# A delta stage that transposes raw activations and applies the norm's reciprocal root to its results

## The edit

`NORMED` of the delta stage becomes 0: raw x is transposed, two quarters early as in the other late stages, the third after the last product, the fourth inside piece 0. DVE's two `norm` instructions go. The reciprocal root enters at three kinds of results:

- chunks with tokens on partitions: `take` scales by `stat` (the same instruction with another scale);
- b and a: in the gate arithmetic on DVE (one multiply and two fused operations in place of a copy and an add);
- convolved channels: tokens lie on the free axis there, so a row is needed that holds the root of each token on every partition. DVE multiplies the identity by the roots (`rstd_diag`), PE multiplies ones by it (`spread_rstd`), DVE copies the row from PSUM (`rstd_row`), and `scale_channels(i)` on DVE writes each chunk times the row to `ct`, two instructions of 128x512. `take_channels(i)` on ACT now reads `ct` and has four instructions instead of six.

`product_ba`, `turn_ba`, `sum_decays` and `decay_differences` stand later among PE's columns, and ACT waits for the roots before it splits its first piece.

```diff
-NORMED = {"ffn": 0, "pool_attn": 0, "delta_ret": 1, "dil_diff": 0}
+NORMED = {"ffn": 0, "pool_attn": 0, "delta_ret": 0, "dil_diff": 0}
...
                 def take_channels(i):
 
-                    j = CONV_CHUNKS[i]
-                    act.wait_ge(used, n0 + 2 * j + 2)
+                    act.wait_ge(M["ct_scaled"], i + 1)
                     if i == 2:
                         act.wait_ge(M["conv_ready"], 1)
                         act.wait_ge(M["co_turned"], 1)
-                    b0 = 2 * (j % 2)
-                    for b in range(2):
-                        nc.scalar.activation(ct[i % 2][:, 2 * b:2 * b + 2, 3:259], psum3(b0 + b, 2), ACT.Copy)
                     for c in range(4):
-                        ins = nc.scalar.activation(co[i % 2][:, c, :], psum3(b0 + c // 2, 2)[:, c % 2, :], ACT.Copy,
+                        ins = nc.scalar.activation(co[i % 2][:, c, :], ct[i % 2][:, c, 3:259], ACT.Copy,
                                                    scale=G["conv"][:, (4 * i + c) * 4 + 3:(4 * i + c) * 4 + 4])
                     ins.then_inc(M["ct_ready"], 1)
...
                 act.wait_ge(params_in, params_at(k))
                 nc.scalar.activation(ba_hi[:, :], G["ba"], ACT.Copy).then_inc(M["ba_hi"], 1)
+                act.wait_ge(rstd_ready, TT * (k + 1))
...
+                def scale_channels(i):
+
+                    j = CONV_CHUNKS[i]
+                    dve.wait_ge(used, n0 + 2 * j + 2)
+                    row = G["rstd_row"].unsqueeze(1).broadcast_to([P, 2, SEQ])
+                    for b in range(2):
+                        ins = nc.vector.tensor_tensor(ct[i % 2][:, 2 * b:2 * b + 2, 3:259], psum3(2 * (j % 2) + b, 2), row, ALU.mult)
+                    ins.then_inc(M["ct_scaled"], 1)
...
+                dve.wait_ge(rstd_ready, TT * (k + 1))
+                for tt in range(TT):
+                    ins = nc.vector.tensor_scalar(G["rstd_diag"][:, tt * P:(tt + 1) * P], ident[:, :], stat[:, 2, tt:tt + 1], None, ALU.mult)
+                ins.then_inc(M["rstd_diag"], 1)
                 dve.wait_ge(M["ba_t_done"], 1)
...
                     if p == 1:
                         dve.wait_ge(M["sums_done"], 1)
                         nc.vector.tensor_copy(gc, bank[5][:, 0:8]).then_inc(M["gcum_copied"], 1)
+                        dve.wait_ge(M["rstd_row_done"], 1)
+                        nc.vector.tensor_copy(G["rstd_row"], bank[4][:, 256:512]).then_inc(M["rstd_row_ready"], 1)
+                        dve.wait_ge(M["rstd_row_ready"], 1)
+                        scale_channels(0)
+                    if p == 3:
+                        scale_channels(1)
...
                         scaled(G["q_qd_u"], G["q_qd_u"], eg, "qd_ready")
+                        scale_channels(2)
...
+                def spread_rstd():
+
+                    pe.wait_ge(M["rstd_diag"], 1)
+                    mm(bank[4][:, 256:512], G["ones"], G["rstd_diag"], start=True, stop=True).then_inc(M["rstd_row_done"], 1)
...
                         if (i, half, c) == (0, 0, 1):
+                            turn_rest(k)
+                        if (i, half, c) == (0, 0, 3):
                             product_ba()
-                        if (i, half, c) == (0, 0, 2):
+                        if (i, half, c) == (0, 1, 0):
                             turn_ba()
-                        if (i, half, c) == (0, 1, 1):
+                            spread_rstd()
+                        if (i, half, c) == (0, 1, 3):
                             sum_decays()
+                        if (i, half, c) == (1, 0, 0):
+                            decay_differences()
```

More of the change, by code:

```diff
@@ L200, in build @@
             "gcum_copied", "e4_ready", "diff_done", "diff_ready", "decay_ready", "ct_ready", "conv_ready",
+            "rstd_diag", "rstd_row_done", "rstd_row_ready", "ct_scaled",
             "co_ready", "co_turned", "tm_ready", "kb_ready", "kt_turned", "kt_ready", "kbt_turned", "kbt_ready",
@@ L275, in build @@
                        ones=128, before=128, after=128, sub=256, below=128, level=768, ret=1024, rope=256,
-                       gdn_norm=128, conv=48, alog_dt=8, ba=64, gates=64, e4=32, gc=8))
+                       gdn_norm=128, conv=48, alog_dt=8, ba=64, gates=64, e4=32, gc=8, rstd_diag=256, rstd_row=256))
         G_PARAMS = ("ones", "before", "after", "sub", "below", "level", "ret", "rope", "gdn_norm", "conv", "alog_dt", "ba")
@@ L1176, in delta_ret @@
                         g2 = lambda a: gates[:, a:a + 8].rearrange("p (t h) -> p t h", t=TT)
-                        dt = G["alog_dt"][:, 4:8].unsqueeze(1).broadcast_to([P, TT, 4])
-                        nc.vector.tensor_copy(g2(40), ba[:, :, 0:4])
-                        link(nc.vector.tensor_tensor(g2(0), ba[:, :, 4:8], dt, ALU.add))
+                        dt = G["alog_dt"][:, 4:8]
+                        nc.vector.tensor_tensor(g2(40), ba[:, :, 0:4], stat[:, 2, :].unsqueeze(2).broadcast_to([P, TT, 4]), ALU.mult)
+                        for tt in range(TT):
+                            ins = nc.vector.scalar_tensor_tensor(out=gates[:, 4 * tt:4 * tt + 4], in0=ba[:, tt, 4:8],
+                                                                 scalar=stat[:, 2, tt:tt + 1], in1=dt, op0=ALU.mult, op1=ALU.add)
+                        link(ins)
                         link(nc.vector.tensor_scalar(gates[:, 8:16], gates[:, 0:8], -1.0, None, ALU.mult))
@@ L1855, in sum_decays, with decay_differences @@
                     ins.then_inc(M["sums_done"], 1)
+                def spread_rstd():
+                    pe.wait_ge(M["rstd_diag"], 1)
+                    mm(bank[4][:, 256:512], G["ones"], G["rstd_diag"], start=True, stop=True).then_inc(M["rstd_row_done"], 1)
+                def decay_differences():
+                    pe.wait_ge(M["ug_ready"], 1)
+                    for tt in range(TT):
+                        ins = mm(bank[6 + tt][:, :], G["ones"], G["decay_oa"][:, tt * 512:(tt + 1) * 512], start=True, stop=True)
+                    ins.then_inc(M["diff_done"], 1)
                 def channels_piece(i, half):
@@ L2023, in hook @@
                         pe.wait_ge(qk_ready, rope0[k] + 1)
-                        pe.wait_ge(M["ct_ready"], 3)
+                        pe.wait_ge(M["ct_scaled"], 3)
                         turn_heads(tok(G["rqk_ob"]), 2).then_inc(M["rqk_turned"], 1)
@@ L2058, in delta_ret @@
                     if p == 4 or p == 6:
-                        pe.wait_ge(M["ct_ready"], p // 2 - 1)
+                        pe.wait_ge(M["ct_scaled"], p // 2 - 1)
                     if p == 8 or p == 12:
@@ L2067, in delta_ret @@
                         chunk_piece(k, n0 + p, p // 2, p % 2, lambda tt, p=p: hook(p, tt))
-                    if p == 1:
-                        pe.wait_ge(M["ug_ready"], 1)
-                        for tt in range(TT):
-                            ins = mm(bank[6 + tt][:, :], G["ones"], G["decay_oa"][:, tt * 512:(tt + 1) * 512], start=True, stop=True)
-                        ins.then_inc(M["diff_done"], 1)
                     if p == 5:
```

## The computation

```python
h = rmsnorm(x, mix_norm)                  # x * rsqrt(mean(x*x) + eps) * gain
qkv, z, b, a, rq, rk, rv, rg = split_cols(h @ w_in, IN0_SPLITS)
qkv = silu(causal_depthwise_conv(qkv, conv_w))        # 4 taps, 3 x 512 channels
q, k, v = split_cols(qkv, ...)            # q and k are normed per head
beta = sigmoid(b)
g = -exp(a_log) * softplus(a + dt_bias)
o_a = gated_delta_rule_chunked(q, k, v, g, beta)
o_b = retention_chunked(rope(rq), rope(rk), rv)
x = x + concat(o_a, o_b) @ w_out          # each normed and gated first
```

## Where the time went without the edit

| what | value |
|---|---|
| median of 3 runs | 2107.82 us (2106.69 to 2108.97) |
| profiled execution, its own time | 2106.81 us |
| its span, first to last instruction | 2105.0 us |
| PE busy / DVE busy / ACT busy | 98% / 73% / 49% |
| mean granted TensorE clock | 0.997 of full |
| last product matmul of the stage before delta | issued at 1243.21 us |
| first matmul of the delta stage | at 1251.30 us |

### Its profile

One profiled execution on the slowest core, in us unless ns is written; L12 is line 12 of the kernel. 1 busy time (PEld: TensorE's weight loads), 2 busy tenths in 40 slices (PEclk: granted clock), 3 DMA queues, 4 the chain that ended last, 5 costly groups with the idle time before them and its releaser, 6 DMA issues.

```text
span 2105.0 us, 27045 instructions
## 1 busy us (share of the span) xinstructions
PE 2067.5 (98%) x9802; PEld 1719.1 (82%) x9802; DVE 1537.3 (73%) x2414; ACT 1026.8 (49%) x1281; POOL 89.3 (4%) x98
## 2 busy tenths in 40 slices
PE   8999999999999999999999999999999999999998
PEld 6888887888788888788888879878888888878887
DVE  6787766877678766687778867547876887676876
ACT  5445554444444555444454447535445444555443
POOL 1000100000100010000010000210001000020000
PEclk9999999999999999999999999999999999999999
DMA  7554534555654453455564543315455555434552
GB/s 289 212 188 165 195 140 147 195 205 196 229 213 179 175 186 140 156 195 205 197 215 180 183 157 141 119 40 200 179 196 193 211 197 190 162 111 168 186 206 106
DMA packets 54003, 376.14 MB, mean 179 GB/s; under 512 B 6528, under 2 KB 6672, under 8 KB 9264
## 3 DMA queue, kind: packets, MB, share of 16 engines
q1 hardware_dynamic: 51120, 364.93, 47.6%
q0 software_dynamic: 2528, 10.22, 1.6%
q10 hardware_dynamic: 288, 0.07, 0.0%
HBM read 374.15 MB, written 1.05 MB: 178 GB/s over the span
## 4 chain that ended last, share of the span: by engine, by line
PE 90%; DVE 4%; ACT 3%; DMA 1%; issue 1%; POOL 0%; POOLq 0%; ACTq 0%; DVEq 0%; SPq 0%
PE bank L1509 27%; PE bank L1511 27%; PE bank L1510 27%; DVE w_lo L929 1%; DMA w_raw<-weights_dram 1%; PE bank L1518 1%; ACT w_hi L460 1%; PE bank L1712 1%; PE bank L1697 0%; DVE mix L1072 0%; DVE mix L981 0%; PE bank L1915 0%; PE bank L1926 0%; PE bank L1873 0%; ACT xn L473 0%
## 5 line engine op out<-in xcount | busy, mean ns | idle before, releaser
L929 DVE TENSOR_TENSOR w_lo<-w_raw,w_hi 128x2048 fp32r<-128x2048 f32 x344 | 786.8, 2291 | 264.2 <-ACT w_hi L460 168.0
L1509 PE MATMUL bank<-w_hi,xt_hi 128*128 128x512 f32 x1888 | 746.7, 396 | 10.5 <-DVE w_lo L929 6.6
L1511 PE MATMUL bank<-w_hi,xt_lo 128*128 128x512 f32 x1888 | 736.6, 390 | 0.0
L1510 PE MATMUL bank<-w_lo,xt_hi 128*128 128x512 f32 x1888 | 735.6, 390 | 0.0
L532 ACT ACTIVATE w_hi<-w_raw 128x2048 fp32r<-128x2048 f32 x192 | 366.5, 1910 | 131.0 <-PE bank L1511 131.0
L1509 PEld LDWEIGHTS bank<-w_hi,xt_hi 128*128 128x128 f32 x1888 | 354.9, 188 | 85.6 <-DVE w_lo L929 9.2
L1511 PEld LDWEIGHTS bank<-w_hi,xt_lo 128*128 128x128 f32 x1888 | 354.6, 188 | 75.2
L1510 PEld LDWEIGHTS bank<-w_lo,xt_hi 128*128 128x128 f32 x1888 | 355.1, 188 | 71.3
L981 DVE STREAM_TRANSPOSE mix<-hid 32x128 f32<-32x128 f32 x1152 | 349.0, 303 | 17.2
L460 ACT ACTIVATE w_hi<-w_raw 128x2048 fp32r<-128x2048 f32 x152 | 290.5, 1916 | 113.6 <-PE bank L1511 100.5
L1509 PE MATMUL bank<-w_hi,ht_hi 128*128 128x512 f32 x672 | 263.3, 392 | 2.8 <-DVE ht_lo L1394 1.5
(11 more groups left out here) (259 smaller groups left out, 1442.3 us busy)
## 6 DMA issues: line engine op xcount, KB each, us to landing
w_raw<-weights_dram SPq DMA_DIRECT2D x345, 1024.0 KB, 4.8
mix<-a_b_gate_dram POOLq DMA_DIRECT2D x4, 1024.0 KB, 15.3
mix<-a_pool_mean_dram POOLq DMA_DIRECT2D x2, 768.0 KB, 6.3
x<-x_dram SPq DMA_DIRECT2D x4, 256.0 KB, 7.0
w_raw<-weights_dram SPq DMA_DIRECT2D x4, 256.0 KB, 5.2
out_dram<-xn SPq DMA_DIRECT2D x2, 512.0 KB, 2.6
mix<-a_pool_w_dram POOLq DMA_DIRECT2D x2, 256.0 KB, 3.6
mix<-g_ret_dram POOLq DMA_DIRECT2D x1, 512.0 KB, 7.1
```

What stands on the lines that cost most here:

```text
L929: nc.vector.tensor_tensor(w_lo[s][:, :], w_raw[s][:, :], w_hi[s][:, :].bitcast(F32), ALU.subtract).then_inc(lo_done, 1)
L1509: nc.tensor.matmul(out, a_hi, b_hi, start=start, stop=False)
L1510: nc.tensor.matmul(out, a_hi, b_lo, start=False, stop=False)
L1511: return nc.tensor.matmul(out, a_lo, b_hi, start=False, stop=stop)
```

## Timing with the edit

Change in run time: +0.22%.

The changed kernel takes 2111.61 us (median of 9 runs, 2110.43 to 2115.2), the kernel before, beside it, 2107.13 us (9 runs, 2103.81 to 2108.97). The ratio is 1.0022 with a 95% interval of 1.0013 to 1.0031: slower by 4.5 us, or 2.7 to 6.5. The forecast was 2111.0. The profiled execution took 2110.43 us.

A forecast was written before the change was run, and what follows sets the result against it. PE bounds the kernel (90% of the chain), with ACT, DVE and POOL chains just behind it that the change lengthens. 0.9 (second chunk) + 1.76 (third chunk) + 1.5 (clock) = 4.2 us on 2106.81: 2111.0, range 2105.8 to 2114.

The forecast's parts named there:

- Entry: Delta stage's start: first matmul 3.9 us sooner, full clock from there 1.75 more, PE alone 5.65 us ahead.
- Gates: At `product_ba`: PE waits some 1.2 us for ACT's and DVE's split; DVE's copy of the result comes 1.1 us sooner.
- First and second chunk: DVE's scaling, then ACT's four: `convolve(0)` ends 0.8 us sooner, but `convolve(1)` begins and PE passes `tm_ready` 0.9 later.
- PE's waits in pieces 4 and 5: PE, ahead of the other engines, waits 2.4 us in piece 4 and 3.3 us behind piece 5.
- Third chunk: Scaling and ACT's four delay `convolve(2)` by 2.9 us, `silu_conv(2)`, POOL's mask and `level_a(1)` by 1.76.
- The clock: One stretch at 1.2 GHz behind PE's longest wait, behind piece 5, partly over before PE resumes: +1.5 us.
- The sum: Whole kernel: 0.9 + 1.76 + 1.5 = 4.2 us on the profiled 2106.81, giving 2111.0.
- the entry's gain carries through: DVE's and ACT's chains give way, `tm_ready` comes 2.4 us sooner: 2103.4, or 2101.2 with the whole 5.65; chance 0.08.
- A fall behind the entry: Rival: a low stretch behind the entry's 2.5 us idle time too, adding 1.4 us: 2112.4, slower; chance 0.17.

The follow-up runs named there:

- e7: The changed kernel with ACT and DVE splitting the b and a weights (`ba_hi`, `ba_lo`) ahead of the fourth quarter and the squares: 2112.29 us, ratio 1.0018 to before.
- e8: The changed kernel as it is, the same program executed and profiled once more: 2111.86 us.
- e4: The changed kernel with `scale_channels(1)` ahead of DVE's weight split for piece 5 in place of behind it: 2109.45 us, ratio 1.0009 to before.
- e2: The changed kernel with ACT's copy of x0, which releases POOL's mask, ahead of `silu_conv(2)`: 2112.53 us, ratio 1.0026 to before.
- e3: The changed kernel with DVE's weight split for piece 11 held back until POOL's first mask is done: 2109.3 us, ratio 1.0007 to before.
- e5: The changed kernel with DVE's eight decay differences right behind `scale_channels(0)`, ahead of the weight split: 2112.44 us, ratio 1.0019 to before.
- e6: The changed kernel with the edits of e2, e3, e4, e5 and e7, and `scale_channels(2)` ahead of a DVE multiply: 2102.82 us, ratio 0.9977 to before.

## Looking back

### Why the prediction was right, and where it was not

- **Entry.** First matmul 3.83 sooner (forecast 3.9), one idle time of 2.49 (2.5). Right. The full clock from there on held in this profile, and not in seven of the nine others that have this entry.
- **Gates.** PE waited 0.84 for `ba_lo`, not 1.2, and DVE's copy came 1.03 sooner (1.1). The wait is part of the chain: without it (e7) PE passes `tm_ready` 1.04 sooner than in e8. The time was no lower for it.
- **First and second chunk.** The row's copy took 0.41 (0.35), the pair of scalings 1.28 to 1.29 (1.3), ACT's four 1.71 (1.65). `convolve(1)` begins 0.88 later (0.9) and PE passes `tm_ready` 0.89 later (0.9). e4 shows that the series is the cause: with it broken up PE passes `tm_ready` 1.66 sooner and doesn't wait there.
- **PE's waits in pieces 4 and 5.** 1.93 and 1.42 for 2.4 and 3.3. The second is smaller since PE ran at 1.2 GHz in between, which the forecast had not laid there; e2, without that stretch, has 3.04. It didn't matter, since `tm_ready` sets when PE goes on.
- **Third chunk: the step that failed.** "`level_a(1)` had been waiting already, so it moves the full +1.76" took the mask's duration as unchanged. Up to the mask's begin it holds (+2.58, forecast +2.66 with the 0.9). But the mask took 4.46 in place of 3.38 and `level_a(1)` moved by 3.66. So the term for the third chunk was 2.77 where 1.76 was forecast, 1.0 too small, and the wait at `level_a(1)` 2.57 for "1.5 us or so". The mask had stood beside DVE's split already in the kernel before (1.13 us of it), so its duration wasn't its own. e2 and e3 show the cause: put 3.14 us ahead of the splits' end the mask takes 5.35, with the split out of the way it takes 2.38 and PE's wait shrinks by 2.1.
- **The clock.** "One such stretch behind the longest wait" was sized at +1.5. In the profile the stretch lay in piece 4, covered, and another one at 1415 cost 0.7; in e8 there were three in the stage. Just where the forecast laid it, behind the wait behind piece 5, it stands in e2, e5 and e7, at 1.5 us each. So a term of this sort was right; its place and size belong to the single execution.
- **The sum.** 2.66 + 1.5 was forecast. The profile has 3.7 in the stage and 0.74 from the clock behind it, less 0.84 that came from elsewhere. The third chunk's term was 1.0 too small and the clock's 0.8 too large, and they offset each other. So that 2111.0 lies so near to 2111.61 is in part luck.
- **The rivals.** The rival that the entry's gain carries through was to decide from `convolve(1)` before 1285.5. That wasn't enough: e4 begins it at 1285.1 in the old frame and takes 2109.45. It took the edits of e4, e5 and e7 and those of the third chunk to come true: e6's 2102.8 is near the 2103.4 worked out for it, though its `tm_ready` comes 4.1 us sooner than before and not 2.4. A fall behind the entry occurs (e8), as that rival had it, in some executions of the kernel and not in others.

### What to carry to other kernels

When a stage's entry is made earlier, list the chains that end just behind PE within the next 100 us. Each takes the gain for itself. Shortening one of them may give its full size (e3, e4) or show nothing in the time (e5, e7), where PE's short waits became one long one with a low stretch behind it. An instruction for which another engine waits belongs ahead of a weight split, if the split isn't needed soon. Compare the waits of two profiles only where their low stretches lie alike. And a duration read from the trace holds only beside the neighbours that it had there.

### What the runs showed of the hardware

POOL's mask (128x1024, two inputs from SBUF) took 2.38 us alone, 2.96, 3.38, 4.46 and 5.35 when it began 0.7, 1.1, 2.3 and 3.1 us ahead of the end of DVE's splits. It lengthens by the time that it stands beside them, less some 0.15, while the splits took 2.29 each in every case. So these two engines don't meet only through semaphores, as the opening of this document has it. The Trainium skill (SBUF — State Buffer, SBUF: two separate sides) has DVE and GpSimd share a pair of ports that one instruction holds until it is done while the other stands still, also where a DVE instruction has two SBUF inputs and the GpSimd instruction reads SBUF. This case's trace agrees (3.14 us beside the splits, 2.97 longer). It shows besides that the second split of a pair goes ahead of a mask that already waits (e2).

The fall to 1.2 GHz that stood open in the forecast: behind a lone wait of 2.49 at the entry it came in seven of the ten profiles that have it, and in three (the changed kernel, e4, e6) it didn't. PE had been busy before, and the waits were the same to 0.01 us. So a wait of this length may bring the fall or not, and e8 beside the first profile shows that it differs between executions of one program. In the other places of the table it came behind the waits of 1.93 to 2.01 in four of six, behind those of 2.55 to 2.59 at `level_a(1)` in five of seven, behind those of 3.04 and 3.06 in three of three, and, with the earlier entry, behind none of those of 1.46 and less. The Trainium skill (TensorE: Matmul & The Clock Gate, Part 1) has the array fall to half rate after an idle stretch. This case's trace agrees with it in seven of the ten; what decides it isn't shown here.
